# Attention products of two groups issued in turn, on opposite halves of TensorE's array

### What is the reference?

```python
def windowed_gqa_sink(q, k, v, sink):
    ...
    s = jnp.einsum('bnqkgd,bnskd->bnkgqs', qb, kb, preferred_element_type=jnp.float32) * HEAD_DIM ** -0.5
    ...
    s = s - slopes[:, :, None, None] * dist.astype(jnp.float32)
    s = jnp.where(valid[None, :, None, None], s, NEG_INF)
    ...
    p = jax.nn.softmax(jnp.concatenate([s, sink_col], axis=-1), axis=-1)[..., :-1]
    out = jnp.einsum('bnkgqs,bnskd->bnqkgd', p.astype(v.dtype), vb)

def diff_attention(q, k, v, lam, subln_g, lambda_init):
    ...
        s = jnp.einsum('bqhcd,bshcd->bhcqs', qblk, k, preferred_element_type=jnp.float32) * HEAD_DIM ** -0.5
        ...
        p = jax.nn.softmax(s, axis=-1)
        w = p[:, :, 0] - lam * p[:, :, 1]
        return jnp.einsum('bhqs,bshe->bqhe', w.astype(v.dtype), v)
    ...
    out = rmsnorm(out, subln_g) * (1.0 - lambda_init)

def memory_attention(qm, mk, mv):
    ...

def reference(...):
    ...
    for i in range(DEPTH):
        h = rmsnorm(x, g[0])
        ...
        mem_out = memory_attention(qm.reshape(B, S, MEM_HEADS, HEAD_DIM), mk, mv)
        o = jnp.concatenate([mix, mem_out], axis=-1) @ w_out
        x = x + rmsnorm(o, g[1])
        h = rmsnorm(x, g[2])
        if i % 2 == 0:
            f = swiglu(h, ffn_w_gate[j], ffn_w_up[j], ffn_w_down[j])
        else:
            f = moe_swiglu(h, moe_w_router[j], moe_w_gate[j], moe_w_up[j], moe_w_down[j])
        x = x + rmsnorm(f, g[3])
    return x
```

### Which lines change?

TensorE's scores and values take a pair of groups or items. Within a pair the products alternate between the two, which lie on opposite halves. Scores of groups g + 3 and g + 4 are issued together at odd g, after the values and before the turning. Values of A and M heads are issued for both heads of a block once the second one's probabilities are copied; B values go alone as before. The sum of squares is issued after the turning. The number of products stays the same. On ScalarE one table load writes its dummy result to another column.

```diff
--- before.py
+++ after.py
@@ -757,7 +757,7 @@
                             finish_block(v - 1)
                     if phase == 1 and g == g1 - 3:
 
-                        load_table(ACT.Sqrt)
+                        load_table(ACT.Sqrt, 2)
                         act.wait_ge(sub_ms, 1)
                         nc.scalar.activation(sub_r[:, :], sub_r[:, :], ACT.Sqrt).then_inc(sub_root, 1)
                 if phase == 0:
@@ -1822,24 +1822,28 @@
                         if t == TT - 1 and c % 2 == 1:
                             last.then_inc(turned, 1)
 
-            def scores(g):
-                kind, h, c = GROUPS[g]
-                if g >= 3:
-
-                    pe.wait_ge(*((exped, g - 2) if GROUPS[g - 3][0] == "M" else (neg_max, g - 2)))
-                if kind == "A":
-                    kv = h // 3
-                    half, q = h % 2, qT[:, h // 2, :]
-                    k = kT[:, kv // 2 if kv % 2 == half else 2 + kv // 2, :]
-                elif kind == "B":
-                    half, q, k = c, qT[:, h, :], kT[:, h, :]
-                else:
-                    half, q, k = h % 2, qmT[:, h // 2, :], mkT[:, h // 2, :]
-                rows = slice(half * HEAD, half * HEAD + HEAD)
+            def scores(*pair):
+
+                for g in pair:
+                    if g >= 3:
+
+                        pe.wait_ge(*((exped, g - 2) if GROUPS[g - 3][0] == "M" else (neg_max, g - 2)))
                 for t in range(TT):
-                    last = nc.tensor.matmul(score_bank(g)[:, t * T:(t + 1) * T], q[rows, t * P:(t + 1) * P], k[rows, :],
-                                            start=True, stop=True)
-                last.then_inc(scored, 1)
+                    for g in pair:
+                        kind, h, c = GROUPS[g]
+                        if kind == "A":
+                            kv = h // 3
+                            half, q = h % 2, qT[:, h // 2, :]
+                            k = kT[:, kv // 2 if kv % 2 == half else 2 + kv // 2, :]
+                        elif kind == "B":
+                            half, q, k = c, qT[:, h, :], kT[:, h, :]
+                        else:
+                            half, q, k = h % 2, qmT[:, h // 2, :], mkT[:, h // 2, :]
+                        rows = slice(half * HEAD, half * HEAD + HEAD)
+                        ins = nc.tensor.matmul(score_bank(g)[:, t * T:(t + 1) * T], q[rows, t * P:(t + 1) * P],
+                                               k[rows, :], start=True, stop=True)
+                        if t == TT - 1:
+                            ins.then_inc(scored, 1)
 
             def turn_probs(v):
                 g = GROUP_OF[v]
@@ -1856,25 +1860,38 @@
                                                    p_buf[:, g % PR, t, kt * P:(kt + 1) * P], ident[:, :])
                 last.then_inc(prob_turned, 1)
 
-            def values(v):
-                g = GROUP_OF[v]
-                kind, h, _ = GROUPS[g]
-                u, _ = block_of(g)
-                pe.wait_ge(probT, v + 1)
-                if u >= 2:
-
-                    done, n = (blk_hi, u - 1) if u - 2 >= 8 else (blk_done, u - 1)
-                    pe.wait_ge(done, n)
+            def values(*pair):
+
+
+                for v in pair:
+                    u, _ = block_of(GROUP_OF[v])
+                    pe.wait_ge(probT, v + 1)
+                    if u >= 2:
+
+                        done, n = (blk_hi, u - 1) if u - 2 >= 8 else (blk_done, u - 1)
+                        pe.wait_ge(done, n)
                 for kt in range(TT):
-                    if kind == "A":
-                        val, rows = vv[:, kt, (h // 3) * HEAD:(h // 3 + 1) * HEAD], slice((h % 2) * HEAD, (h % 2 + 1) * HEAD)
-                    elif kind == "B":
-                        val, rows = vv[:, kt, h * P:(h + 1) * P], slice(0, P)
-                    else:
-                        val, rows = mv[:, kt, h * HEAD:(h + 1) * HEAD], slice((h % 2) * HEAD, (h % 2 + 1) * HEAD)
-                    last = nc.tensor.matmul(bank[4 + u % 2][rows, 0:T], val, pT[:, v % 2, kt, :],
-                                            start=(kt == 0), stop=(kt == TT - 1))
-                last.then_inc(pv_done, 1)
+                    for v in pair:
+                        kind, h, _ = GROUPS[GROUP_OF[v]]
+                        u, _ = block_of(GROUP_OF[v])
+                        half = slice((h % 2) * HEAD, (h % 2 + 1) * HEAD)
+                        if kind == "A":
+                            val, rows = vv[:, kt, (h // 3) * HEAD:(h // 3 + 1) * HEAD], half
+                        elif kind == "B":
+                            val, rows = vv[:, kt, h * P:(h + 1) * P], slice(0, P)
+                        else:
+                            val, rows = mv[:, kt, h * HEAD:(h + 1) * HEAD], half
+                        ins = nc.tensor.matmul(bank[4 + u % 2][rows, 0:T], val, pT[:, v % 2, kt, :],
+                                               start=(kt == 0), stop=(kt == TT - 1))
+                        if kt == TT - 1:
+                            ins.then_inc(pv_done, 1)
+
+            def values_upto(v):
+
+                if GROUPS[GROUP_OF[v - 1]][0] == "B":
+                    values(v - 1)
+                elif block_of(GROUP_OF[v - 1])[1]:
+                    values(v - 2, v - 1)
 
             def sum_squares(v):
 
@@ -1894,8 +1911,7 @@
                 pe.wait_ge(evac_dve, by_dve(before_last))
                 if phase == 0:
                     pe.wait_ge(k_swapped, 32)
-                for g in range(PHASES[phase][0], PHASES[phase][0] + 2):
-                    scores(g)
+                scores(PHASES[phase][0], PHASES[phase][0] + 1)
 
             def spread_roots(i):
                 for f in range(2):
@@ -1908,26 +1924,26 @@
 
             def attention(phase):
                 g0, g1 = PHASES[phase]
-                scores(g0 + 2)
+                scores(g0 + 2, g0 + 3)
                 v0 = min(v for v, g in GROUP_OF.items() if g >= g0)
                 for g in range(g0, g1):
-                    if g + 3 < g1:
-                        scores(g + 3)
-                    if g in ITEM_OF:
-                        v = ITEM_OF[g]
-                        if v - 2 >= v0:
-                            sum_squares(v - 2)
-                        if v - 1 >= v0:
-                            values(v - 1)
+                    v = ITEM_OF.get(g)
+                    if v is not None and v > v0:
+                        values_upto(v)
+                    if g % 2 == 1 and g + 3 < g1:
+                        scores(g + 3, g + 4)
+                    if v is not None:
                         if phase == 1 and v == v0:
                             keep_busy(12, (v + 1) % 2)
                         turn_probs(v)
+                        if v - 2 >= v0:
+                            sum_squares(v - 2)
                 if phase == 1:
                     pe.wait_ge(sub_ms, 2)
                     pe.wait_ge(exped, g1 - 1)
                     for i in range(B_HEADS // 2):
                         spread_roots(i)
-                values(ITEM_OF[g1 - 1])
+                values_upto(ITEM_OF[g1 - 1] + 1)
 
             def gate_or_up(h, first_bank, tiles):
```

### What does the profiler show before the change?

One profiled execution on the slowest core, in us unless ns is written; L12 is line 12 of the kernel. 1 busy time (PEld: TensorE's weight loads), 2 busy tenths in 40 slices (PEclk: granted clock), 3 DMA queues, 4 the chain that ended last, 5 costly groups with the idle time before them and its releaser, 6 DMA issues.

```text
span 1454.7 us, 17827 instructions
## 1 busy us (share of the span) xinstructions
PE 1382.1 (95%) x6909; PEld 1146.3 (79%) x6909; DVE 1178.7 (81%) x1055; ACT 987.1 (68%) x992; POOL 44.7 (3%) x53
## 2 busy tenths in 40 slices
PE   7999999999898879999999999999999899999985
PEld 7857888888696677888888888788887788888773
DVE  6475655555758578999998999999999999899996
ACT  6464634333545566888787888888788878778783
POOL 1140000000001110000000000000000000000000
PEclk9999999999999989999999999999999999999998
DMA  7604555455350548999999999999999999999991
GB/s 266 210 1 159 175 200 203 174 195 181 128 206 29 194 149 295 360 391 394 396 393 393 395 394 393 393 395 394 393 394 395 393 393 394 395 391 393 394 395 65
DMA packets 184048, 431.09 MB, mean 296 GB/s; under 512 B 6780, under 2 KB 9892, under 8 KB 183956
## 3 DMA queue, kind: packets, MB, share of 16 engines
q1 hardware_dynamic: 182996, 426.82, 79.0%
q0 software_dynamic: 960, 3.05, 0.7%
HBM read 428.53 MB, written 1.05 MB: 295 GB/s over the span
## 4 chain that ended last, share of the span: by engine, by line
PE 71%; DVE 12%; DMA 9%; ACT 4%; issue 2%; SPq 0%; DVEq 0%; ACTq 0%
PE bank L1734 17%; PE bank L1736 16%; PE bank L1735 16%; PE bank L2113 6%; PE bank L2114 6%; DVE w_lo L1051 6%; DMA raw<-in_moe_w_up_dram 5%; DMA arena<-in_moe_w_up_dram 3%; ACT w_hi L610 3%; PE bank L2161 2%; PE bank L1875 1%; DMA raw<-in_moe_w_gate_dram 1%; PE bank L1840 1%; PE bank L2084 1%; PE bank L2093 1%
## 5 line engine op out<-in xcount | busy, mean ns | idle before, releaser
L1051 DVE TENSOR_TENSOR w_lo<-raw,w_hi 128x2048 fp32r<-128x2048 f32 (+2 forms) x238 | 534.2, 2268 | 53.2 <-ACT w_hi L610 52.0
L610 ACT ACTIVATE w_hi<-raw 128x2048 fp32r<-128x2048 f32 (+2 forms) x238 | 448.0, 1902 | 136.0 <-PE bank L1736 101.5
L1051 DVE TENSOR_TENSOR w_lo<-arena,w_hi 128x2048 fp32r<-128x2048 f32 x168 | 379.7, 2285 | 19.2 <-ACT w_hi L610 18.5
L610 ACT ACTIVATE w_hi<-arena 128x2048 fp32r<-128x2048 f32 x168 | 319.5, 1917 | 58.8 <-PE bank L1736 29.7
L1734 PE MATMUL bank<-w_hi,act_hi 128*128 128x512 f32 (+1 forms) x792 | 310.1, 392 | 7.1 <-DVE act_lo L1167 4.1
L1736 PE MATMUL bank<-w_hi,act_lo 128*128 128x512 f32 (+1 forms) x792 | 305.4, 386 | 0.0
L1735 PE MATMUL bank<-w_lo,act_hi 128*128 128x512 f32 (+1 forms) x792 | 304.8, 385 | 0.0
L2113 PE MATMUL bank<-w_hi,act_hi 128*128 128x512 f32 x448 | 180.5, 403 | 3.6 <-DVE w_lo L1051 3.4
L1734 PEld LDWEIGHTS bank<-w_hi,act_hi 128*128 128x128 f32 x792 | 149.3, 188 | 37.8 <-DVE act_lo L1167 5.0
L2114 PE MATMUL bank<-w_lo,act_hi 128*128 128x512 f32 x448 | 176.2, 393 | 0.0
L1736 PEld LDWEIGHTS bank<-w_hi,act_lo 128*128 128x128 f32 x792 | 149.2, 188 | 30.7
(11 more groups left out here) (243 smaller groups left out, 1458.3 us busy)
## 6 DMA issues: line engine op xcount, KB each, us to landing
arena<-in_moe_w_down_dram SPq DMA_DIRECT2D x58, 1024.0 KB, 14.1
raw<-in_moe_w_gate_dram SPq DMA_DIRECT2D x57, 1024.0 KB, 14.6
raw<-in_moe_w_up_dram SPq DMA_DIRECT2D x57, 1024.0 KB, 14.0
arena<-in_moe_w_gate_dram SPq DMA_DIRECT2D x55, 1024.0 KB, 14.3
arena<-in_moe_w_up_dram SPq DMA_DIRECT2D x55, 1024.0 KB, 14.4
raw<-in_moe_w_down_dram SPq DMA_DIRECT2D x54, 1024.0 KB, 13.9
raw<-in_ffn_w_gate_dram SPq DMA_DIRECT2D x14, 1024.0 KB, 5.5
raw<-in_ffn_w_up_dram SPq DMA_DIRECT2D x14, 1024.0 KB, 5.2
```

The costliest lines, as they stand in the source:

```text
L610: nc.scalar.activation(w_hi[:, ring, :, 0:width], src[:, :, 0:width], ACT.Copy).then_inc(cut_hi, 1)
L1051: nc.vector.tensor_tensor(w_lo[:, ring, :, 0:width], raw_at(h)[0][:, :, 0:width], w_hi[:, ring, :, 0:width].bitcast(F32), ALU.subtract).th ...
```

### What were the times without the change?

| what | value |
|---|---|
| median of 3 runs | 1457.3 us |
| profiled execution, time | 1456.81 us |
| profiled execution, span | 1454.7 us |
| TensorE busy | 1382.1 us (95%) |
| VectorE busy | 1178.7 us (81%) |
| ScalarE busy | 987.1 us (68%) |
| phase 0 attention | about 69 to 115 us |
| phase 1 attention | about 445 to 490 us |

### What did the forecast say?

TensorE bounds the first attention, VectorE after pairing and in the second until its end. About 7.5 us from the first and 2.5 from the second give 1457.3 - 10 = 1447.3; predicted 1447.5 us, range 1443 to 1453.5.

### Faster or slower?

Run time stayed within half a per cent, down by 0.32%.

The changed kernel takes 1453.54 us (median of 9 runs, 1452.3 to 1455.18), the kernel before 1457.3 us (9 runs of the same comparison). The ratio is 0.9968 with a 95% interval of 0.9955 to 0.9981, so it is faster, by 2.8 to 6.6 us. The forecast was 1447.5.

The account below looks back on a forecast made before the run.

Parts of the forecast that it names:

- TensorE was the limit of the first attention, and pairing ended that: First attention: TensorE sets the pace at 2.66 us per A head; pairing cuts a pair from 5.3 to 3.5 us.
- A small slip in the forecast's sum: First attention: a pair of heads costs TensorE 2.28 + 2 x 0.59 = 3.5 us, from scores 1.14, values 1.1.
- VectorE would set the new pace at 4.9 us per pair of A heads: First attention, A heads: VectorE becomes the limit at 2.44 us per head, saving 12 x 0.22 = 2.6 us.
- the second term: First attention, four memory heads and tail: 2.35 us per head in series, VectorE about 1.7; saves some 5 us.
- The products in turn as the mechanism: Scores and values: alternate issue on opposite halves cuts pairs from 2.12 to about 1.14 and 2.02 to about 1.1 us.
- The end of the second attention, about 2.5 us: Second attention's end: of VectorE's 3.21 us idle before the last sum of squares, about 2.5 us go.
- What follows starts earlier by the same amount, dense and expert stages alike: After the attentions: each stage begins when attention ends, so the whole saving of 10 us reaches the end.
- The rival that the transfers of the expert weights swallow the gain: Expert stage: not in the prediction; the filling experiment's alternative, time staying at 1453.5 within 1.5; no chance given.
- The rival, half the clock all through the attention at 1465 us: Attention: TensorE granted half its clock, 3.5 us per pair become 7, kernel about 1465 us; slower given 0.05.

### Why the prediction missed

**TensorE was the limit of the first attention, and pairing ended that: right.** Two groups' scores on opposite row halves take 1.14 us and two heads' values on opposite column halves 1.08, as estimated. TensorE's busy time in the stretch from 74 to 105 us fell from 31.0 to 20.5 us. The Trainium skill, page "TensorEngine Tiling (Array Packing)", section "Key Properties", says that different tiles execute in parallel; the trace agrees, for the 1.14 us of two groups' scores are hardly more than the 1.06 that one group's cost in the chain before. A small slip in the forecast's sum changes nothing: 1.14 and 1.1 are 2.24 us for a pair's scores and values, not 2.28.

**VectorE would set the new pace at 4.9 us per pair of A heads (the twelve windowed heads): right.** The pace is 4.79 us.

**The first attention would give 7.5 us, 2.6 by the A heads and some 5 by the four memory heads and the tail: the second term was too large.** The stretch fell from 45.8 to 38.9 us, 6.9 less, but 1.6 of that was the kernel before running its opening at half clock in the one trace that was read. With the kernel before at full clock (44.2 us, in the trace of a run with idle stretches filled) the change is worth 5.3 us: 3.5 by the end of the twelfth head's values (34.9 us from the first scores before, 31.4 after) and 1.8 behind it (9.3 and 7.5). The forecast's own figures for the memory heads, 2.35 us in place of 1.7 four times, give 2.6 and not 5. That the total looked right is in part luck.

**The products in turn as the mechanism: more than was needed.** The forecast spoke of alternate issue. With the pairs kept and the products of a pair group after group the kernel took 1452.73 us, no slower than in turn. What gives the gain is the order of the queue: two groups side by side, and no wait on a slow engine just in front of them. With scores paired behind values that wait for ScalarE's copy the kernel took 1460.54 us, with the same pair ahead of them 1456.7.

**The end of the second attention, about 2.5 us: nearly right.** VectorE's wait for the last sum of squares fell from 3.21 to 2.55 us, and from VectorE's first step to the first product behind the attention it took 42.01 us and not 43.95: 1.9 less.

**"What follows starts earlier by the same amount, dense and expert stages alike": wrong, and this is the step that failed.** The forecast put the cost of the clock in those stages at nothing. The attentions gave 8.8 us in the traces and the span 3.2. In the profiled execution 2.5 us went before the first attention and the rest after it, where the same products ran at half the clock at 136, 386 and 553 us and at full clock before the change. The 2.5 us of the input stage have no cause in the change that the runs show: the code ahead of them is the same in all the kernels, yet the five traces of kernels with pairs and no filling start their first attention at 68.9, 69.0, 70.3, 70.7 and 71.5 us, with half-clock stretches of different length at 12 to 22 us (none in the first of these, from 16 to past 22 us in the last), and the kernel before starts it at 69.0. The rest was tested: with idle stretches of TensorE filled by transposes of the identity the changed kernel took 1449.07 us, 4.5 less, all four stretches at full clock; the kernel before with the same filling took 1457.11. So the main cause of the outcome is this: the change makes the kernel faster because it takes TensorE off the path of the first attention's A heads and shortens the end of the second attention. With the clock at full on both sides the first gives 5.3 us; the second gave 1.9 in the traces, 7.2 together. Median against median the kernel gains 3.8, because TensorE is granted half its clock in stretches of dense work behind idle gaps, whose cost the forecast had not counted; filling the gaps gives 4.5 us back.

The rival that the transfers of the expert weights swallow the gain does not hold. Through the expert stage, with 394 GB/s in both kernels, the start of the same work stays 2.9 to 3.3 us earlier after the change.

**The rival, half the clock all through the attention at 1465 us: it did not come, but it is real.** With only the values paired TensorE stayed at half its clock through the first attention and the kernel took 1491.76 us. The changed kernel's mean clock was 0.979 to 0.983 in nine runs and no run was over 1455.18 us.

**What stays open.** Why the clock falls at more of these places after the change than before is not shown: the gaps themselves, such as 2.19 us before the dense stage, are as long in both. The kernel before runs at a mean clock of 0.978 to 0.989 and takes 1455.22 to 1464.59 us in 26 runs, so its median holds losses of its own, and one trace of it does not say where. With both kernels filled the medians are 8.0 us apart but the profiled executions only 1.8, since the filled kernel before takes from 1452.12 us at a mean clock of 0.99 to 1460.06 at 0.983, and the filled changed kernel, by its trace, still loses clock at the end of its first attention and in its last 60 us. The 7.2 us are an estimate put together from three traces, and in the second attention's the clock of the changed kernel was 0.59 from 446 to 450 us; no two kernels that ran differ by just that.

### What carries over to other kernels?

Work on opposite halves of the array overlaps when it stands side by side in the queue, for rows and for columns; put nothing that waits on a slow engine right ahead of it, or a loop through several engines can take more than was saved. A saving on the path is worth its size only at the same clock: compare the granted clock of the same work in both traces, in the stage that was changed too, and try filling short idle gaps of TensorE in front of dense stretches before judging such a change. Try halves of a change with care, since one half alone can be far worse than none.

### What did the runs show of the hardware that was not expected?

- Group after group on opposite halves overlaps as fully as product by product: eight score instructions in 1.14 us, eight value instructions in 1.09.
- TensorE can stay at 1.2 GHz while it is busy. With only the values paired it was granted 0.50 from 80 to 130 us with 9.22, 9.11 and 9.08 us of work in each 10 between 80 and 110, and again 0.50 from 480 to 510 us, where it was busy for all of the 30 us. The Trainium skill, page "TensorE: Matmul & The Clock Gate", part 1, has activity release the slower level; in this run it did not, and the measurement decides. In the first attention the clock came back at about 133 us, near the end of eight transposes in a row.
- The same code in front of the first attention ran at 1.00 from 4 to 24 us in one trace and at 0.50 from 16.0 to 22.4 us in another, which put the first scores at 68.9 and 71.5 us.
- Eighty more transposes in idle time that compute nothing took 4.5 us off a kernel of 1453 us.
